# Row transposes between the two halves of the down products, their split between the last two weight splits

## What was changed

On TensorE the transposes of the next rows move from ahead of the down products to between their two halves (piece 4, then piece 5). On ScalarE and VectorE the split of the transposed rows moves behind the split of piece 4, ahead of that of piece 5. Operations and buffers are the same.

```diff
@@ ScalarE, body @@
+                if not first:
+                    hi(b, 4)
+                if not last:
                     x_hi(b + 1)
                 if not first:
-                    hi(b, 4)
                     hi(b, 5)
                     y_out(b - 1)
@@ VectorE, body @@
                 if not last:
                     lo(b + 1, 3)
+                if not first:
+                    lo(b, 4)
+                if not last:
                     x_lo(b + 1)
                 if not first:
-                    lo(b, 4)
                     lo(b, 5)
                     y_out(b - 1)
@@ TensorE @@
-            def down(b, first=False):
+            def down(b, first=False, between=None):
...
                     ins.then_inc(e_used[4 + h], 1)
+                    if h == 0 and between is not None:
+                        x_transposes(between)
...
-            x_transposes(2)
-            down(0, True)
+            down(0, True, between=2)
             hid_transposes(1)
...
                 gate_up(b + 1, False)
-                x_transposes(b + 2)
-                down(b)
+                down(b, between=b + 2)
                 hid_transposes(b + 1)
```

## The program it belongs to

```python
def run_block(args):
    xb_i, e = args
    hid = jax.nn.silu(xb_i @ w_gate[e]) * (xb_i @ w_up[e])   # (rows, 1024) @ (1024, 512), twice
    return hid @ w_down[e]                                   # (rows, 512) @ (512, 1024)

yb = lax.map(run_block, (xb, blk_e))
y = jnp.zeros((T + 1, D), f32).at[buf_tok].add(yb.reshape(P, D).astype(f32) * buf_w[:, None])
```

## The kernel as it stood

| | |
|---|---|
| median of 3 runs | 1564.08 us (1563.35 to 1568.37) |
| profiled execution | 1566.09 us, span 1564.4 us |
| busy over the span | TensorE 1428.9 us (91%), VectorE 1077.7 us (69%), ScalarE 861.4 us (55%), GpSimd 385.9 us (25%) |
| high splits of expert weights (L443) | 193 of 1914 ns mean |
| low splits of expert weights (L447) | 193 of 2288 ns mean |
| loads of expert pieces | 193 of 1024 KB, 10.8 us median from issue to landing |
| DMA over the whole span | mean 225 GB/s |

### Its profile

One profiled execution on the slowest core, in us unless ns is written; L12 is line 12 of the kernel. 1 busy time (PEld: TensorE's weight loads), 2 busy tenths in 40 slices (PEclk: granted clock), 3 DMA queues, 4 the chain that ended last, 5 costly groups with the idle time before them and its releaser, 6 DMA issues. The chain is left out here.

```text
span 1564.4 us, 24029 instructions
## 1 busy us (share of the span) xinstructions
PE 1428.9 (91%) x7847; PEld 1232.9 (79%) x7847; DVE 1077.7 (69%) x1678; ACT 861.4 (55%) x1197; POOL 385.9 (25%) x487
## 2 busy tenths in 40 slices
PE   5999999999999999999999459899999999999980
PEld 5899999989899998989999337667666766766660
DVE  5686445468565546865554658888889888888853
ACT  4645433465453336645332426677777777777742
POOL 1123122012221511122122222333233233313123
PEclk9999999999999999999999769999999999999995
DMA  6225433243543324432436269999999999999967
GB/s 235 87 98 193 138 122 121 95 151 110 179 125 122 122 83 150 137 132 81 155 122 243 86 219 376 354 379 378 369 374 372 377 379 380 380 372 383 367 193 252
DMA packets 72320, 351.61 MB, mean 225 GB/s; under 512 B 10753, under 2 KB 11410, under 8 KB 47506
## 3 DMA queue, kind: packets, MB, share of 16 engines
q1 hardware_dynamic: 58050, 310.38, 54.0%
q0 software_dynamic: 9824, 25.28, 7.0%
q10 hardware_dynamic: 4368, 14.94, 2.4%
HBM read 322.75 MB, written 28.65 MB: 225 GB/s over the span
## 5 line engine op out<-in xcount | busy, mean ns | idle before, releaser
L447 DVE TENSOR_TENSOR wlo<-est,whi 128x2048 fp32r<-128x2048 f32 x193 | 438.6, 2288 | 76.6 <-ACT whi L443 75.9
L443 ACT ACTIVATE whi<-est 128x2048 fp32r<-128x2048 f32 x193 | 366.3, 1914 | 105.0 <-PE ps L1806 72.8
L940 DVE TENSOR_TENSOR w<-stage,w 128x1024 fp32r<-128x1024 f32 x171 | 219.2, 1308 | 47.9 <-ACT w L651 45.8
L651 ACT ACTIVATE w<-stage 128x1024 fp32r<-128x1024 f32 x171 | 175.2, 1056 | 91.6 <-PE ps L1380 78.0
L1804 PE MATMUL ps<-whi,xT 128*96 128x512 f32 x512 | 205.5, 401 | 12.1 <-DVE xT L1751 11.8
L1806 PE MATMUL ps<-whi,xT 128*96 128x512 f32 x512 | 203.9, 398 | 0.0
L1805 PE MATMUL ps<-wlo,xT 128*96 128x512 f32 x512 | 202.8, 396 | 0.0
L1378 PE MATMUL ps<-w,hT 128*128 128x384 f32 x576 | 199.3, 346 | 2.5 <-DVE w L940 2.5
L1380 PE MATMUL ps<-w,hT 128*128 128x384 f32 x576 | 193.0, 335 | 0.0
L1379 PE MATMUL ps<-w,hT 128*128 128x384 f32 x576 | 192.7, 335 | 0.0
L1378 PE MATMUL ps<-hT,w 128*128 128x384 f32 x408 | 138.3, 339 | 3.6 <-DVE w L940 3.6
(11 more groups left out here) (237 smaller groups left out, 2684.3 us busy)
## 6 DMA issues: line engine op xcount, KB each, us to landing
est<-wexp SPq DMA_DIRECT2D x193, 1024.0 KB, 10.8
stage<-wmix SPq DMA_DIRECT2D x171, 512.0 KB, 3.7
H<-x_all SPq DMA_DIRECT2D x9, 512.0 KB, 8.0
XR<-x_all SPq DMA_DIRECT2D x9, 512.0 KB, 5.4
x_scratch<-XR ACTq DMA_DIRECT2D x9, 512.0 KB, 2.6
h_scratch<-H ACTq DMA_DIRECT2D x9, 512.0 KB, 2.9
cx<-x_scratch SPq DMA_DIRECT2D x9, 512.0 KB, 7.8
y_all<-co ACTq DMA_DIRECT2D x9, 512.0 KB, 6.9
```

Source lines behind the costliest of these rows:

```text
L443: act.activation(whi[q][:], est[q][:], ACT.Copy).then_inc(e_hi[q], 1)
L447: vec.tensor_tensor(wlo[q][:], est[q][:], whi[q][:].bitcast(F32), ALU.subtract).then_inc(e_lo[q], 1)
L651: act.activation(whl[w % 2][0][:, q * PIECE:(q + 1) * PIECE], stage[r % STAGE][:], ACT.Copy)\
L940: vec.tensor_tensor(whl[w % 2][1][o], stage[r % STAGE][:], whl[w % 2][0][o].bitcast(F32), ALU.subtract).then_inc(w_lo, 1)
```

## Forecast, written ahead of the run

The prediction took TensorE to bound the expert stage. New idle time of 50 us, less up to 22 us from two old waits, was to add net about 29 us: 1593 us, range 1576 to 1614.

## Timing with the edit

Change in run time: +1.8%.

The changed kernel took 1593.38 us (median of 4 runs, 1592.44 to 1593.69) against 1566.22 us before (1563.35 to 1569.23): 1.0176 times as long, 95% interval 1.0153 to 1.0199.

The account below looks back on a forecast made before the run.

Parts of the forecast that it names:

- The main cause: Expert stage: row split, behind both splits of down piece 4, ends late; TensorE idles about 1.7 us in 30 blocks, 50 us.
- The move of the transposes: TensorE: eight transposes, about 0.8 us, go behind half of a block's down products, with no work added.
- The sum: Whole kernel: 50 us new idle time less up to 22 us of old waits, net about 29 us, 1593 us.
- The step that failed: TensorE's waits: later transposes give the gather 2.8 us more, removing its 14.1 us and most of the split's 7.6 us.
- What held the old period: Expert stage: TensorE bounds it, busy 97% of a stretch at full granted clock, DMA engines as full beside it.
- The other side: Transfers set the block's period, new idle replaces lost time, gather's wait vanishes: about 1550 us; faster by over 0.3%: 0.09.

## Afterwards

### Why the prediction was right, and which step was not

**The main cause.** The prediction set up a chain: the first half of the down products frees piece 4's split buffers, then come its high split on ScalarE (1.92 us), its low split on VectorE (2.29 us) and only then VectorE's row split (1.02 us), and the next gate products wait for that. It put TensorE's idle time at 1.7 us in each of 30 blocks, 50 us; the trace shows 1.64 us in each of 30 blocks, 49.1 us. That chain is why the kernel went from 1566.22 to 1593.38 us. Two runs show that its links are these. With the split order alone, and the transposes in their old place, the kernel took 1621.67 us. With only VectorE's row split put back ahead of the low split of piece 4, it took 1566.46 us, like the kernel before; the wait for the row split fell to 23.0 us in the stage, not to nothing.

**The move of the transposes.** It was said to add no cost on TensorE. That held: with the transposes moved alone, and the splits in their old order, the time was 0.9984 of before (0.9967 to 1.0001). Beside the new split order the move even helps, because the half product that starts the chain no longer waits for the 0.82 us of transposes: 1593.38 against 1621.67 us.

**The sum.** 50 us of new idle time less up to 22 us of old waits was to give 1593 us. From 950 us on, TensorE's wait for the row split is 49.1 us where the kernel before had 7.6 us for the split and 14.1 us for gathered rows: 27.4 us more, and the profiled spans differ by 27.6.

**The step that failed** is the reason given for the waits that go: "The later transposes give the gather some 2.8 us more, so I expect the 14.1 us to go, and most of the 7.6 us, which follows from late rows." They went, and the sum came out, but a longer block is enough for that: with the split order alone the transposes stand as early as ever, and the gather's wait is gone from the stage as well. With the transposes moved alone that wait is also gone, but 21.2 us of waits for the row split stand in its place, and the time is that of before. So the 22 us were not there for the move to win: whatever held the old period, held it with another wait. Nor do the 7.6 us follow from late rows. Seven of these nine waits, 6.0 us, stand in blocks in which TensorE did not wait for the gather at all, and with half a megabyte a block less to load they fell to 0.6 us while the gather's wait stayed at 13.7 us.

**What held the old period** is settled in part. The prediction read it as TensorE's, at full granted clock (the window of 100 us that it read has 0.98; three others of the stage have 1.00), with the DMA engines as full beside it. That share of about one is weak evidence: it stood at 1.02 with 379 GB/s before, at 1.01 with 361 GB/s after, at 0.99 with 344 GB/s in the kernel with the split order alone, and still at 1.00 with 350 to 361 GB/s where the transposes were moved and half a megabyte a block was left out. Leaving that out brought back 7 us in the old order and 11 us with the transposes moved, of about 21 us of waits; so transfers hold a part. For the rest, the trace with fewer bytes and the transposes moved points at the pair list that GpSimd's queue fetches: VectorE waits for it 14 times (14.7 us), and after each of these TensorE waits for the row split, for as long to within 0.04 us. No run took that wait away, so it is read from the trace and not shown by a change; what makes the gather late in the old order stays open. In the changed kernel ScalarE does not wait for expert pieces at all in the stage, so there the chain holds the time and the transfers do not.

**The other side** was put at about 1550 us, for the case that the transfers set the period and the gather's wait vanishes. Where the 2.29 us low split was out of the chain and the gather's wait had vanished, the kernels took 1565.0 and 1566.46 us: no order tried here, at full bytes, came near it.

The Trainium skill (Perfetto Trace Analysis, section Optimization Strategy) says that a consistent bubble, the same gap repeating on the engine that should be saturated, can mean that there isn't enough SBUF or PSUM for the next tile. The gap here is as regular as that, 1.64 us in each of 30 blocks. With the same buffers, putting one VectorE operation back in its old place brought the time back to 1566.46 us, so the order makes the loss. But the chain starts when the single pair of split buffers of piece 4 comes free; whether a second pair would shorten it too was not tried.

### What to carry to other kernels

When an operation is moved behind another in an engine's program, as the row split behind the split of piece 4 here, it inherits all that the other waits for: follow that chain from the event that starts it to the engine that waits at its end, with durations from the rows, and compare it with what that engine still has to do. A wait in the profile is a gain only if nothing else stands just behind it; here a wait of 14 us for the gather could be taken away and came back as a wait for the split, at the same time (1565.0 us). Moving the producer, the transposes, later cost nothing in net here; moving the consumer, the row split, behind a longer chain cost 27 us with that move and 55 us without it.

### What the runs showed of the hardware

The granted clock of TensorE followed its idle gaps. With gaps of 1.64 us in each block, in the changed kernel, it stood at 1.00 in the stage's windows of 100 us. With gaps of 2.3 us, in the kernel with the split order alone, it stood at 0.98, which one window of the kernel before shows too. With gaps of 3.0 us, in the kernel with only ScalarE's row split put back ahead of the high split of piece 4, it stood at 0.88 to 0.91. There, in one block, the second to the fifth matmul after the gap started 0.23 us apart, as usual, and from 1208.90 us on seven took 0.43 us each from start to start; the stretch from 1209.0 to 1211.8 us has a granted clock of 0.50, the 1.2 GHz level. That made these waits more than twice as dear: 40.8 us of waiting and 54.1 us of longer busy time more than the changed kernel, 94.9 of the 95.3 us between the two.

The Trainium skill (Perfetto Trace Analysis, section Matmul Optimizations) says that the matmul engine scales its power with utilization and that matmuls should run back to back; the trace of the kernel with ScalarE's row split put back agrees in so far as its clock fell to 0.50 behind the gaps, with those 54.1 us.
